# Half of a filter's taps computed a period ahead, tables fetched between attention heads, folds shared by GpSimd and VectorE

**Profile.** How to read it: one execution, slowest core, us unless ns; L and a number is a source line. 1 busy time by engine, 2 the same in 40 slices (tenths; PEclk the granted TensorE clock), 3 DMA queues, 4 the chain that set the end, 5 groups by cost and what they waited for, 6 DMA issues and landing times. The chain is left out here.

```text
span 882.4 us, 13703 instructions; the slowest of 8 cores (872.3 to 882.4 us)
## 1 busy us (share of the span) xinstructions
PE 733.2 (83%) x5780; PEld 584.6 (66%) x5780; DVE 442.1 (50%) x500; ACT 305.5 (35%) x375; POOL 137.7 (16%) x200
## 2 busy tenths in 40 slices
PE   3689999999998999998798667887888887765676
PEld 2579888999998998886487233554555554534454
DVE  4933565536539984465323304254555545444473
ACT  6712223315444563344323031433233333302141
POOL 4030000000000000000000335261615243000000
PEclk9589999999999999999669687999989999967588
DMA  8632122224432454298328174585674836581060
GB/s 248 213 113 77 43 96 96 72 96 143 144 108 96 144 191 143 64 293 228 118 73 230 48 194 117 143 204 137 146 190 94 221 77 163 158 199 39 26 247 24
DMA packets 64975, 120.35 MB, mean 136 GB/s; under 512 B 5490, under 2 KB 39506, under 8 KB 64018
## 3 DMA queue, kind: packets, MB, share of 16 engines
q1 hardware_dynamic: 56146, 94.26, 36.7%
q0 software_dynamic: 8768, 25.22, 10.7%
HBM read 81.18 MB, written 6.82 MB: 100 GB/s over the span
## 5 line engine op out<-in xcount | busy, mean ns | idle before, releaser
L120 DVE TENSOR_TENSOR win_split<-win_raw,win_split 128x2048 fp32r<-128x2048 f32 x40 | 91.3, 2289 | 51.4 <-ACT win_split L116 51.4
L1317 DVE TENSOR_TENSOR products<-psum,spectra 128x1024 f32<-128x1024 f32 x48 | 58.5, 1218 | 80.6 <-PE psum L1152 80.1
L116 ACT ACTIVATE win_split<-win_raw 128x2048 fp32r<-128x2048 f32 x40 | 76.2, 1912 | 44.1 <-PE psum L618 25.5
L1054 POOL TENSOR_TENSOR filter_folded<-filter_taps 128x512 f32<-128x512 f32 x48 | 60.0, 1273 | 158.7 <-DVE filter_taps L1306 146.6
L337 PE MATMUL psum<-xa_high,win_split 128*128 128x512 f32 x192 | 78.3, 408 | 2.7 <-PEq L155 2.7
L594 PE MATMUL psum<-xe_high,win_split 128*128 128x128 f32 (+2 forms) x320 | 60.8, 286 | 3.5 <-DVE win_split L120 3.5
L1296 DVE TENSOR_TENSOR filter_taps<-psum,decay_chunk 128x1024 f32<-128x1024 f32 x24 | 29.3, 1220 | 59.7 <-PE psum L1086 46.9
L1116 PE MATMUL psum<-filter_mid,dft_sb 128*64 128x256 f32 x384 | 49.7, 412 | 6.9 <-DMA filter_mid<-stage_filter 5.6
L594 PEld LDWEIGHTS psum<-xe_high,win_split 128*128 128x128 f32 x320 | 51.6, 196 | 4.3 <-DVE win_split L120 4.1
L339 PE MATMUL psum<-xa_high,win_split 128*128 128x256 f32 x192 | 54.3, 283 | 0.0
L618 PE MATMUL psum<-win_split,xe_high 128*128 128x512 f32 x144 | 47.7, 409 | 7.8 <-DVE win_split L120 7.8
(11 more groups left out here) (205 smaller groups left out, 1661.0 us busy)
## 6 DMA issues: line engine op xcount, KB each, us to landing
win_raw<-in_w_in SPq DMA_DIRECT2D x40, 1024.0 KB, 6.3
decay_chunk<-in_decay SPq DMA_DIRECT2D x6, 1024.0 KB, 10.1
filter_mid<-stage_filter SPq DMA_DIRECT2D x24, 256.0 KB, 7.8
filter_mid<-stage_filter POOLq DMA_DIRECT2D x24, 256.0 KB, 8.1
x_tok<-in_x_nat SPq DMA_DIRECT2D x8, 512.0 KB, 7.9
alibi_head<-in_alibi SPq DMA_DIRECT2D x8, 512.0 KB, 3.9
wout_raw<-in_w_out SPq DMA_DIRECT2D x4, 1024.0 KB, 12.8
v_tok_d<-z_tok POOLq DMA_DIRECT2D x6, 512.0 KB, 3.0
```

The lines of the kernel that those rows point to most:

```text
L116: act.activation(self.slot(u)[:, 0, :], self.raw[u % self.n_raw][:], ACT.Copy).then_inc(self.high_done, 1)
L120: dve.tensor_tensor(self.slot(u)[:, 1, :], self.raw[u % self.n_raw][:], self.slot(u)[:, 0, :].bitcast(F32), ALU.subtract).then_inc(self.lo ...
L1054: pool.tensor_tensor(folded[:, slots(n), h].rearrange("p j o c -> p j (o c)"), tapped[:, n % 2, 0].rearrange("p j o c -> p j (o c)"), tapp ...
L1317: dve.tensor_tensor(prod.rearrange("p (x k) n -> p x k n", x=2), ps[:, 4 + g % 2, :].rearrange("p (x n) -> p x n", x=2).unsqueeze(2).to_br ...
```

**Timings so far.**

| what | value |
|---|---|
| median of 3 runs | 890.99 us |
| the profiled execution's own time | 884.26 us |
| its span (slowest core) | 882.4 us |
| TensorE matmuls busy | 733.2 us (83%) |
| VectorE busy | 442.1 us (50%) |
| ScalarE busy | 305.5 us (35%) |
| GpSimd busy | 137.7 us (16%) |
| the 48 folds on GpSimd | 60.0 us, 1273 ns each |
| the 48 products on VectorE (L1317) | 58.5 us, 1218 ns each |

**Reference program.**

```python
def _hyena_filters(L, w1, b1, w2, b2, w3, b3, w4, freq):
    ...
    h = (h @ w4.astype(f32)).reshape(L, HY_ORDER, 2, HY_WIDTH)
    ...
    decay = jnp.exp(-t * jnp.abs(deltas)[None, :])
    h = h * (decay + HY_MOD_SHIFT)[:, None, None, :]
    h_fwd, h_bwd = h[:, :, 0], h[:, :, 1]
    k_circ = jnp.concatenate([h_fwd, jnp.zeros((1, HY_ORDER, HY_WIDTH), f32), h_bwd[1:][::-1]], axis=0)
    return jnp.fft.rfft(k_circ, axis=0)

def _fft_conv(u, k_f, skip):
    L = u.shape[1]
    U = jnp.fft.rfft(u, n=2 * L, axis=1)
    y = jnp.fft.irfft(U * k_f[None], n=2 * L, axis=1)[:, :L]
    return y + u * skip.astype(jnp.float32)

def _hyena(z_in, conv_w, conv_b, w1, b1, w2, b2, w3, b3, w4, freq, skip):
    ...
    v, x1, x2 = jnp.split(zc, 3, axis=-1)
    k_f = _hyena_filters(L, w1, b1, w2, b2, w3, b3, w4, freq)
    y = x1 * _fft_conv(v, k_f[:, 0], skip[0])
    y = x2 * _fft_conv(y, k_f[:, 1], skip[1])
    return y
```

**Modification.** The fetch of the mix's tables is issued behind the score table of the third head instead of behind that of the eighth. In the period's order, `taps` 0 and 1 are those of a chunk three ahead (`e`), and stand among the last steps of the period before; `filter`, `first`, `inverse`, `spectrum` and `second` stand in another order around them. The sum of the two directions (`folded[.., 0]`) stays on GpSimd, the difference (`folded[.., 1]`) is computed on VectorE, and each has its own semaphore.

```diff
@@ -724,7 +724,8 @@
                     if e >= 2:
                         sync.wait_ge(sc_ready, e - 1)
                     sync.dma_start(table[:, e % 2, :], io["alibi"][e]).then_inc(table_in[e % 2], 16)
-                fetch_next(sync)
+                    if e == 2:
+                        fetch_next(sync)
 
             @block.tensor
             def _(pe):
@@ -886,23 +887,21 @@
 def mix_period(step, k):
 
 
-    c, b, f = k, k + 1, k + 2
+    c, b, f, e = k, k + 1, k + 2, k + 3
 
     def of(n, name, *args):
         if 0 <= n < CHUNKS:
             step(name, n, *args)
 
-    of(f, "taps", 0)
     of(c, "last", 0)
     of(c, "last", 1)
-    of(f, "taps", 1)
+    of(f, "filter", 0)
     of(c, "first", 1, 0)
-    of(f, "filter", 0)
-    of(c, "first", 1, 1)
     of(f, "taps", 2)
     of(f, "filter", 1)
+    of(c, "first", 1, 1)
+    of(f, "taps", 3)
     of(b, "second", 0, 0)
-    of(f, "taps", 3)
     of(f, "filter", 2)
     of(b, "second", 0, 1)
     of(f, "filter", 3)
@@ -910,23 +909,29 @@
     of(b, "second", 0, 2)
     of(b, "second", 0, 3)
     of(f, "first", 0, 0)
+    of(f, "first", 0, 1)
     of(b, "inverse", 1)
-    of(f, "first", 0, 1)
     of(c, "second", 1, 0)
+    of(e, "taps", 0)
     of(c, "second", 1, 1)
-    for g in range(4):
+    for g in range(2):
         of(f, "spectrum", g)
-        if g % 2:
-            of(c, "second", 1, 2 + g // 2)
+    of(c, "second", 1, 2)
+    for g in range(2, 4):
+        of(f, "spectrum", g)
+    of(c, "second", 1, 3)
+    of(e, "taps", 1)
+    for g in range(4, 6):
+        of(f, "spectrum", g)
     of(c, "own")
-    for g in range(4, 8):
+    for g in range(6, 8):
         of(f, "spectrum", g)
     of(c, "own_last")
 
 
 def mix_steps(step):
     step("zero", 0)
-    for k in range(-2, CHUNKS):
+    for k in range(-3, CHUNKS):
         mix_period(step, k)
 
 
@@ -974,8 +979,8 @@
     y_count = lambda i: 2 * i + (i + 3) // 4
 
     with ExitStack() as ctx:
-        zero_full, zero_ready, taps_full, row_cleared, taps_ready, folded_ready, f_full, f_kept, k_full, k_kept = sems(
-            ctx, nc, "zero_full", "zero_ready", "taps_full", "row_cleared", "taps_ready", "folded_ready", "f_full", "f_kept", "k_full",
+        zero_full, zero_ready, taps_full, row_cleared, taps_ready, sum_ready, diff_ready, f_full, f_kept, k_full, k_kept = sems(
+            ctx, nc, "zero_full", "zero_ready", "taps_full", "row_cleared", "taps_ready", "sum_ready", "diff_ready", "f_full", "f_kept", "k_full",
             "k_kept")
         sent_f = sems(ctx, nc, *[f"sent_f{j}" for j in range(NJ)])
         sent_d = sems(ctx, nc, *[f"sent_d{j}" for j in range(NJ)])
@@ -1001,6 +1006,10 @@
                 if j in classes:
                     eng.dma_start(flat(back[:, j:j + 1]), mid_t[class_rows(j)].rearrange("q m c -> q (m c)")).then_inc(back_in[j], 16)
 
+        def fold(eng, n, h, op, ready):
+            eng.tensor_tensor(folded[:, slots(n), h].rearrange("p j o c -> p j (o c)"), tapped[:, n % 2, 0].rearrange("p j o c -> p j (o c)"),
+                              tapped[:, n % 2, 1].rearrange("p j o c -> p j (o c)"), op).then_inc(ready, 1)
+
         def regroup_filter(eng, c, n, j):
             eng.wait_ge(f_kept, 4 * c + n + 1)
             if n == 0 and c:
@@ -1050,9 +1059,7 @@
                     pool.wait_ge(taps_ready, at + 1)
                     if at >= 2:
                         pool.wait_ge(f_full, at - 1)
-                    for h, op in ((0, ALU.add), (1, ALU.subtract)):
-                        pool.tensor_tensor(folded[:, slots(n), h].rearrange("p j o c -> p j (o c)"), tapped[:, n % 2, 0].rearrange("p j o c -> p j (o c)"),
-                                           tapped[:, n % 2, 1].rearrange("p j o c -> p j (o c)"), op).then_inc(folded_ready, 1)
+                    fold(pool, n, 0, ALU.add, sum_ready)
 
                 def first(c, o, n):
                     regroup_class(pool, c, o, n, ODD)
@@ -1089,7 +1096,8 @@
 
                 def filter(c, n):
                     at = 4 * c + n
-                    pe.wait_ge(folded_ready, 2 * at + 2)
+                    pe.wait_ge(sum_ready, at + 1)
+                    pe.wait_ge(diff_ready, at + 1)
                     if at:
                         pe.wait_ge(f_kept, at)
                     if n == 0 and c:
@@ -1291,7 +1299,8 @@
                         dve.wait_ge(dec_in, 16 * (c + 1))
                     dve.wait_ge(taps_full, at + 1)
                     if at >= 2:
-                        dve.wait_ge(folded_ready, 2 * at - 2)
+                        dve.wait_ge(sum_ready, at - 1)
+                        dve.wait_ge(diff_ready, at - 1)
                     t = tapped[:, n % 2]
                     op = dve.tensor_tensor(t.rearrange("p d j o c -> p (d j) o c"), ps[:, 0:2, :].rearrange("p d (j o c) -> p (d j) o c", j=2, o=2),
                                            dec[:, n].unsqueeze(2).to_broadcast([P, 4, 2, CH]), ALU.mult)
@@ -1304,6 +1313,10 @@
                         if c == 0:
                             dve.wait_ge(zero_ready, 1)
                         dve.tensor_copy(t[0:1, 0, 0], zero[0:1, :, c * CH:(c + 1) * CH]).then_inc(taps_ready, 1)
+                    dve.wait_ge(taps_ready, at + 1)
+                    if at >= 2:
+                        dve.wait_ge(f_full, at - 1)
+                    fold(dve, n, 1, ALU.subtract, diff_ready)
 
                 def second(c, o, g):
                     at = nth["second", c, o, g]
```

**Forecast.** The prediction took TensorE's waits in the mix, where it works through one fixed order of steps, as what is lost. Its sum, 18 + 8 + 7 - 10 - 4 = 19 us, led from 891 to 872 us, range 857 to 888 us.

**Effect.** The edit saved 0.89% of the run time.

The changed kernel took 880.71 us in the median of 20 runs, against 889.13 us for the kernel before in 20 runs beside them. The ratio is 0.9911, with a 95% interval from 0.9889 to 0.9933: about 8 us faster, less than half of the 19 us forecast. The highest single runs of both kernels (932.95 and 935.31 us) lie in a slower state of the chip, and the ratio leaves such runs out. The profiled execution took 882.48 us, with a span of 880.7 us on core 4.

A forecast was written before the change was run, and what follows sets the result against it.

The forecast's parts named there:

- 4 us lost in the attention: In the attention, the fourth head's score table now stands behind the fetch of the mix's tables: 4 us lost.
- The start of the mix: At the mix's start, tables fetched between heads remove a 5.3 us wait and perhaps 2 us of lowered clock: 7 us.
- The waits for the folds: Before the filter transforms, taps a period ahead and filter steps moved apart give back some 18 of 25.8 us.
- The wait before the own rows: In the mix, two spectrum steps and the next chunk's taps now stand before the own rows: some 8 of 12.3 us.
- The 10 us charged for VectorE's new work: 24 subtractions may each hold VectorE about 2 us, delaying products: 10 us more waiting at the inverse and second transforms.
- The mix as a whole: The mix behind its start: 18 us at the folds plus 8 at the own rows, less 10 charged; 16 us expected.
- The strongest way to the other side: Subtractions colliding 24 times 2 us, attention held up 10 us, against 33 us gains: 916 us; slower by over 2%: 0.04.

**Why the prediction had the direction and missed the size.**

**The outcome and its main cause.** The forecast was 19 us less, 872 us; 8.4 us less came (889.1 to 880.7 us). The time lies inside the stated range of 857 to 888 us, but the gain is less than half of the forecast. The cause of the missing part is the early fetch of the mix's tables. With the fetch put back behind the last score table and all else kept, the kernel took 863.8 us, 0.9708 of the kernel before; with the fetch moved alone, the kernel before took 906.9 us, a ratio of 1.0170. So the new order and the shared folds were worth 25 us and the fetch took 17 of them. Of the two the order is what counts: with it alone and the late fetch the kernel took 861.4 us, with the shared folds alone 880.5 us.

**The step that failed: "4 us lost in the attention".** The prediction saw that the fourth head's score table would stand behind the fetch, whose last table had landed 19.2 us after its issue. It then charged 4 us. The eight heads, from the first masking of scores to the last, took 53.9 us in place of 34.6 us (medians of the cores), 19.3 us more. The wait was seen and mis-sized, and what follows it was not in the sum:

- The slack of the table was never worked out. It was issued at 442.7 us and landed 21.2 us later; the third head had been masked at 444.1 us, and the fourth followed the third by 6.0 us in the kernel before. That puts the need at about 450 us, and a landing even 19.2 us after the issue at 461.9 us, a gap of 12 us. The trace of the kernel before gives nearly the same without the result: on the same core the third table was issued at 433.8 us, the issues of the fetch took 7.2 us, and the fourth head was masked at 447.6 us; with 0.4 us for the third table's own issue, 433.8 + 0.4 + 7.2 + 19.2 is 460.6 us, 13 us too late. Measured on this core (core 4), the stretch up to the fourth masking grew by 13.8 us.
- The clock was left out. TensorE had no work for 11 us and then ran the next 31 us at 1.2 GHz, busy for 30.3 us of them. From the fourth masking to the eighth 30.6 us went by in place of 19.3 us, at a granted clock of 0.50 in place of 1.00 and with fewer matmuls. That is a second loss of 11.3 us, nearly as large as the first and after the wait was over.

That the queue did it, not the traffic as such, is shown: with the same 5.0 MB in five parts between the heads, the heads took 35.3 us, and the kernel 858.9 us, 0.9647 of the kernel before. With the whole fetch on ScalarE's queue the slowest table landed after 11 to 12 us in place of 21 to 23 us, and the kernel took 869.8 us.

**The start of the mix: 7 us expected, about 3 us found.** Expected were the wait of 5.3 us for the last table of the mix, and 2 us of lowered clock behind it. The wait did go. From the last masked scores to the mix's first instruction on VectorE the median fell from 21.8 to 18.6 us only. In place of the table TensorE waited 1.8 us for its own sequencer there, on every core. And the clock stayed low: the six matmuls behind it took 5.3 us at a granted clock of 0.50 before (490 to 496 us) and after (508.5 to 513.9 us).

**The waits for the folds: 18 us of 25.8 expected, 23.4 found.** 2.4 us are left. The prediction gave the 18 us to the new order. With the order alone (both folds on GpSimd) 11.3 us were left, so it brings some 14.5 us; the rest needs the difference on VectorE, for which the prediction counted only costs. With the sharing alone 14.4 us were left.

**The wait before the own rows: 8 us of 12.3 expected, 8.4 found.** Right in size. The view with the 12.3 us ends before the last of the six waits; over the whole mix it went from 15.9 to 7.5 us (medians of the cores). It is mostly the order's: 9.0 us stood there with the order alone, 15.8 us with the sharing alone.

**The 10 us charged for VectorE's new work were not lost there.** The prediction feared that a subtraction beside GpSimd's sum holds VectorE for 2 us, since an operation of that kind had taken 1.47 us beside a running fold. In the changed kernel all 24 subtractions took 0.69 us. The waits for products at the inverse went from 17.5 to 20.5 us, 3 us more. What came instead, and was not in the sum, is DMA: on the slowest cores the waits for the regrouped filter and data (`filter_mid` and `data_mid_b`) went from 5.6 + 8.0 to 18.1 + 11.7 us, 16.2 us more. In the median of the cores it is nearly all the filter's, 5.8 to 17.8 us, against 7.0 to 8.0 us for the data. The early fetch isn't the cause, for with the fetch put back the filter's wait was 15.9 us; nor is the order by itself (6.3 us) or the sharing by itself (8.7 us). It comes with both. From 600 to 800 us the filter's regroupings landed in 10.1 us in place of 8.5 us on GpSimd's queue and in 14.9 in place of 10.1 us on the sync queue, those of `data_mid_b` on the sync queue in 14.0 in place of 10.0 us. That TensorE, no longer held by the folds, reaches its second factor before these transfers have landed fits these numbers, but was not tested; neither was which of the transfers holds up the others.

**The mix as a whole: 16 us expected, 23 found.** That it beat the forecast is in part luck, for half of the gain is no wait. On the two slowest cores the mix had 338.2 - 251.2 = 87.0 us without matmuls before and 318.3 - 239.7 = 78.6 us after, 8.4 us less. The other 11.5 us are the same 2,952 matmuls in less busy time, at a mean granted clock of 0.90 in place of 0.86 (in the medians of the 8 cores, 11.2 us less idle time and 12.3 us less busy time):

```profile
495.30:833.50 338.20, 251.18 (x2952) 163.85 (x2952) 150.70 (x210) 96.42 (x120) 109.34 (x144) 0.86 0.55 138
```

```profile
513.90:832.20 318.30, 239.67 (x2952) 158.90 (x2952) 158.56 (x234) 95.54 (x120) 90.63 (x120) 0.90 0.62 146
```

(The first is the kernel before, the second the one after: stretch, length, busy PE, PEld, DVE, ACT and POOL, granted clock, DMA share, GB/s.) 251.2 us times 0.86 / 0.90 is 240.0 us, so the clock accounts for the lower busy time. What raised it is open. Less waiting as such doesn't explain it: the order alone has 72.6 us without matmuls at 0.88, both changes with the late fetch 74.4 us at 0.90, and the sharing alone 79.5 us at 0.87, where the kernel before has 86.9 us at between 0.86 and 0.87 (medians of the cores). For the mix behind its start the prediction's sum had waits only.

**The strongest way to the other side** was subtractions that collide, each holding VectorE for 2 us, and an attention held up by 10 us, ending at 916 us. The second half came true and worse, with 16.1 us; the first did not happen, and the mix's gain of 23.0 us was larger than what the attention lost.

**What to carry to other kernels.**

Before a fetch is moved up in a queue, write down for the next transfer behind it when it is issued, what it stands behind, and when it is needed; the slack is one subtraction. Small parts between the transfers that others need kept the early start and cost the heads next to nothing here (35.3 against 34.6 us), where one block cost 17 us. A wait of TensorE that lowers its clock has a second price, here 13.8 us of waiting and 11.3 us of slow matmuls behind it. And two measures against the same wait don't add up: here the shared folds took nearly all that the order had left of it, and TensorE waited almost as much longer for the transfers behind.

**What the runs showed of the hardware.**

Two operations with two inputs in SBUF, one on VectorE and one on GpSimd, do not slow each other evenly in these traces: the one that starts second is held up, and the first is not. In the changed kernel VectorE starts first, here by some 0.05 us (start, duration, engine, line, operation):

```profile
520.93 0.69 DVE L1010 TENSOR_TENSOR filter_folded<-filter_taps 128x512 f32<-128x512 f32 x1
520.98 1.77 POOL L1010 TENSOR_TENSOR filter_folded<-filter_taps 128x512 f32<-128x512 f32 x1 [1.64 <-DVE filter_taps L1305]
```

VectorE's takes 0.69 us, and GpSimd's 1.77 us (the median of its 24), about 0.5 us more than the 1.27 us of a fold in the kernel before. In the kernel before, GpSimd was already at work on a fold when VectorE began to write a product (`y_spectrum`), and VectorE's 0.43 us became 1.47 us. The Trainium skill, "SBUF — State Buffer", section "Who interferes with whom", states this rule: a VectorE instruction with two SBUF inputs contends with a GpSimd instruction that reads SBUF, and issue order decides which of them is held. Both traces agree with it. The forecast's 2 us for each subtraction took VectorE for the one that waits; it starts first, and so it is not held.
